# First pass of the expert search: one row number out early, the other fifteen in two halves of eight

### What does this kernel compute?

```python
def peer_ffn(h, w_q, sub_keys, u, v):
    q = (h @ w_q).reshape(B, S, PEER_HEADS, 2, PEER_D_KEY // 2)      # 8 heads, 2 halves of 128
    s = jnp.einsum('bshcd,hckd->bshck', q, sub_keys)                 # 128 key scores for each half
    s_top, i_top = lax.top_k(s, PEER_TOPK)                           # the best 16 of each half
    cand = s_top[..., 0, :, None] + s_top[..., 1, None, :]           # 256 pairs
    cand_idx = i_top[..., 0, :, None] * PEER_N_KEYS + i_top[..., 1, None, :]
    best_s, best_pos = lax.top_k(cand.reshape(B, S, PEER_HEADS, -1), PEER_TOPK)
    experts = jnp.take_along_axis(cand_idx..., best_pos, axis=-1)    # 16 experts of each head
    gate = jax.nn.softmax(best_s, axis=-1)
    ...
    act = gelu(einsum('btd,bthkd->bthk', hb, u[eb]))                 # a row of u for each
    return einsum('bthk,bthkd->btd', gb * act, v[eb])                # a row of v for each
```

### What was edited?

The key scores are read where they are in PSUM, not copied first. In the first pass, the two best of the first search give the best pair's row number at once, and it is written to a tile of its own (`first_expert`) that the first gather reads. The remaining numbers come in two halves: positions, grids and sums for the best eight, then the second search of eight pairs, then the same for those. The two grids of a pass are made by one operation each in place of two. The second pass makes all sixteen at once, with the same helpers. `expert_ready` counts four events in place of two, so the waits on it are renumbered; `turn_keys` of the first pass waits for the whole of it, as before.

```diff
@@ -228,6 +228,7 @@
         tri_short = sb("tri_short", P, BF16)
         gate = sb("gate", 64)
         expert, last_rows = sb("expert", EXPERTS, I32), sb("last_rows", QUARTERS, I32)
+        first_expert = sb("first_expert", 1, I32)
         dot, act_row, choice_gate = sb("dot", EXPERTS), sb("act_row", EXPERTS), sb("choice_gate", EXPERTS)
 
         bank = [ctx.enter_context(nc.psum_tensor(f"bank{i}", [P, 512], F32)) for i in range(8)]
@@ -739,7 +740,7 @@
 
             def turn_keys(p):
 
-                pe.wait_ge(ev("expert_ready"), p + 1)
+                pe.wait_ge(ev("expert_ready"), p + 3)
                 pe.transpose(bank[4][0:2 * TOPK, 2 * P:3 * P], keys, ident).then_inc(ev("keys_turned"), 1)
 
             def spread_ids(p):
@@ -879,8 +880,8 @@
             pool.dma_start(sub_keys[:, :], a["sub_keys"]).then_inc(ev("sub_keys_in"), 16)
             for m, (kind, e) in enumerate(gathers):
                 n = N_STREAM + m
-                if kind == "u" and e % TOPK == 0:
-                    pool.wait_ge(ev("expert_ready"), e // TOPK + 1)
+                if kind == "u" and e in (0, 1, 8, TOPK):
+                    pool.wait_ge(ev("expert_ready"), (0, 1, 8, TOPK).index(e) + 1)
                 if m < SLOTS:
                     pool.wait_ge(piece_used, n - SLOTS + 1)
                 else:
@@ -904,7 +905,7 @@
                         .then_inc(gathered[n % SLOTS], 16)
                 else:
                     pool.indirect_dma_start(slot_ap(n), None, a["peer_" + kind],
-                                            bass.IndirectOffsetOnAxis(ap=expert[:, e:e + 1], axis=0))\
+                                            bass.IndirectOffsetOnAxis(ap=first_expert[:, :] if m == 0 else expert[:, e:e + 1], axis=0))\
                         .then_inc(gathered[n % SLOTS], 16)
 
 
@@ -1543,12 +1544,13 @@
              .then_inc(ev("h2_ready"), 1)
 
 
-            sc, sc2, cand, cand2, eq, eq2 = (top[:, n * 256:(n + 1) * 256] for n in range(6))
+            sc2, cand, cand2 = (top[:, n * 256:(n + 1) * 256] for n in range(3))
+            same_place = top[:, 1024:1536]
             sv, sif = top[:, 1536:1568], top[:, 1568:1600]
             si = top[:, 1600:1632].bitcast(U32)
             best, pos = top[:, 1632:1648], top[:, 1648:1664].bitcast(U32)
-            pa, pb = top[:, 1664:1680].bitcast(U32), top[:, 1680:1696].bitcast(U32)
-            paf, pbf = top[:, 1696:1712], top[:, 1712:1728]
+            places = top[:, 1664:1696].bitcast(U32)
+            places_f = top[:, 1696:1728]
             key0, key1 = keys[:, 0:TOPK], keys[:, TOPK:2 * TOPK]
             mat = lambda x: x.rearrange("p (k a) -> p k a", k=TOPK)
             rows = lambda x: x.unsqueeze(2).broadcast_to([P, TOPK, TOPK])
@@ -1557,20 +1559,25 @@
             def best_keys(s):
                 v.wait_ge(ev("key_scores"), s + 1)
                 v.wait_ge(ev("iota_made"), 1)
-                st.apart(v.tensor_copy(sc, bank[5][:, 0:256]))
-                v.nop().then_inc(ev("key_scores_kept"), 1)
-                halves = [(sc[:, c * P:(c + 1) * P], sc2[:, c * P:(c + 1) * P], sv[:, c * 16:(c + 1) * 16],
+                halves = [(bank[5][:, c * P:(c + 1) * P], sc2[:, c * P:(c + 1) * P], sv[:, c * 16:(c + 1) * 16],
                            si[:, c * 16:(c + 1) * 16]) for c in range(2)]
 
                 for x, y, val, at in halves:
                     st.mark(v.max(val[:, 0:8], x))
                 st.wait()
                 v.nop(nofuse=True)
+                if s == 0:
+                    for x, y, val, at in halves:
+                        st.mark(v.max_index(at[:, 0:8], val[:, 0:8], x))
+                    st.wait()
+                    v.scalar_tensor_tensor(first_expert[:, :], si[:, 0:1], float(NKEY), si[:, TOPK:TOPK + 1], ALU.mult, ALU.add)\
+                     .then_inc(ev("expert_ready"), 1)
                 for x, y, val, at in halves:
-                    st.mark(v.max_index(at[:, 0:8], val[:, 0:8], x))
+                    if s > 0:
+                        st.mark(v.max_index(at[:, 0:8], val[:, 0:8], x))
                     st.mark(v.match_replace(y, val[:, 0:8], x, FLOOR))
                 st.wait()
-                v.nop(nofuse=True)
+                v.nop(nofuse=True).then_inc(ev("key_scores_kept"), 1)
                 for x, y, val, at in halves:
                     st.mark(v.max(val[:, 8:16], y))
                 st.wait()
@@ -1582,32 +1589,43 @@
                 v.nop(nofuse=True)
 
             def best_pairs():
+                st.mark(v.tensor_copy(sif, si))
                 st.apart(v.tensor_tensor(mat(cand), rows(sv[:, 0:16]), cols(sv[:, 16:32]), ALU.add))
-                st.mark(v.tensor_copy(sif, si))
                 st.apart(v.max(best[:, 0:8], cand))
-                st.mark(v.max_index(pos[:, 0:8], best[:, 0:8], cand))
+
+            def first_eight():
+                st(v.max_index(pos[:, 0:8], best[:, 0:8], cand))
+
+            def other_eight():
                 st.apart(v.match_replace(cand2, best[:, 0:8], cand, FLOOR))
                 st.apart(v.max(best[:, 8:16], cand2))
                 st(v.max_index(pos[:, 8:16], best[:, 8:16], cand2))
-                st.mark(v.tensor_scalar(pa, pos, 4, None, ALU.logical_shift_right))
-                st(v.tensor_scalar(pb, pos, 15, None, ALU.bitwise_and))
-                st.mark(v.tensor_copy(paf, pa))
-                st(v.tensor_copy(pbf, pb))
-
-            def experts_of(s):
-                both = ((paf, eq, key0), (pbf, eq2, key1))
-                for place_, e, _ in both:
-                    st.mark(v.tensor_tensor(mat(e), rows(place_), cols(iota16), ALU.is_equal))
-                st.wait()
-                for c, (_, e, _) in enumerate(both):
-                    st.mark(v.tensor_tensor(mat(e), mat(e), cols(sif[:, c * 16:(c + 1) * 16]), ALU.mult))
-                st.wait()
-                for _, e, key in both:
-                    st.mark(v.tensor_reduce(key, mat(e), AX.X, ALU.add))
-                st.wait()
-                v.scalar_tensor_tensor(expert[:, s * TOPK:(s + 1) * TOPK], key0, float(NKEY), key1, ALU.mult, ALU.add)\
-                 .then_inc(ev("expert_ready"), 1)
-                st(v.scalar_tensor_tensor(id_f[:, s * TOPK:(s + 1) * TOPK], key0, float(NKEY), key1, ALU.mult, ALU.add))
+
+            def experts_at(s, at, n):
+
+                sides = lambda x: x.rearrange("p (c k) -> p c k", c=2)[:, :, at:at + n]
+                wide = [P, 2, n, TOPK]
+                grid = same_place[:, 0:2 * n * TOPK].rearrange("p (c k a) -> p c k a", c=2, k=n)
+                st.mark(v.tensor_scalar(places[:, at:at + n], pos[:, at:at + n], 4, None, ALU.logical_shift_right))
+                st(v.tensor_scalar(places[:, TOPK + at:TOPK + at + n], pos[:, at:at + n], 15, None, ALU.bitwise_and))
+                st(v.tensor_copy(sides(places_f), sides(places)))
+                st(v.tensor_tensor(grid, sides(places_f).unsqueeze(3).broadcast_to(wide),
+                                   iota16.unsqueeze(1).unsqueeze(1).broadcast_to(wide), ALU.is_equal))
+                st(v.tensor_tensor(grid, grid, sif.rearrange("p (c a) -> p c a", c=2).unsqueeze(2).broadcast_to(wide), ALU.mult))
+                st(v.tensor_reduce(sides(keys), grid, AX.X, ALU.add))
+                k0, k1, out = key0[:, at:at + n], key1[:, at:at + n], slice(s * TOPK + at, s * TOPK + at + n)
+                v.scalar_tensor_tensor(expert[:, out], k0, float(NKEY), k1, ALU.mult, ALU.add).then_inc(ev("expert_ready"), 1)
+                st.mark(v.scalar_tensor_tensor(id_f[:, out], k0, float(NKEY), k1, ALU.mult, ALU.add))
+
+            def last_experts():
+
+                for q in range(QUARTERS):
+                    ins = v.tensor_scalar(last_rows[:, q:q + 1], id_f[:, EXPERTS - 1:EXPERTS], float(QUARTERS), float(q),
+                                          ALU.mult, ALU.add)
+                ins.then_inc(ev("last_rows_ready"), 1)
+
+            def gates_in(s):
+
                 g = choice_gate[:, s * TOPK:(s + 1) * TOPK]
                 v.tensor_scalar(g, best, best[:, 0:1], None, ALU.subtract).then_inc(ev("choice_in"), 1)
 
@@ -1620,16 +1638,10 @@
                 v.tensor_scalar(g, g, total, None, ALU.mult).then_inc(ev("gates_kept"), 1)
                 v.wait_ge(ev("gates_kept"), s + 1)
 
-            def last_experts():
-
-                for q in range(QUARTERS):
-                    ins = v.tensor_scalar(last_rows[:, q:q + 1], id_f[:, EXPERTS - 1:EXPERTS], float(QUARTERS), float(q),
-                                          ALU.mult, ALU.add)
-                ins.then_inc(ev("last_rows_ready"), 1)
-
             def low_ids(s):
 
                 ids = id_f[:, s * TOPK:(s + 1) * TOPK]
+                st.wait()
                 st.mark(v.tensor_scalar(id_low[:, s * TOPK:(s + 1) * TOPK], ids, float(NKEY * NKEY), None, ALU.subtract))
 
             def make_row_picks():
@@ -1677,11 +1689,6 @@
```

(18 more changed lines are left out.)

### What does the profiler show before the change?

How to read it: one execution, slowest core, us unless ns; L and a number is a source line. 1 busy time by engine, 2 the same in 40 slices (tenths; PEclk the granted TensorE clock), 3 DMA queues, 4 the chain that set the end, 5 groups by cost and what they waited for, 6 DMA issues and landing times.

```text
span 784.2 us, 11531 instructions; the slowest of 8 cores (780.4 to 784.2 us)
## 1 busy us (share of the span) xinstructions
PE 586.5 (75%) x4831; PEld 380.5 (49%) x4831; DVE 364.9 (47%) x659; ACT 266.6 (34%) x470; POOL 95.2 (12%) x84
## 2 busy tenths in 40 slices
PE   5699999999899999999877755555672365644446
PEld 3587878866568877887763200101221143322212
DVE  3934581525436674744431100002057976666552
ACT  3533231341325634322331100000111697755431
POOL 1200000000000000000000000000033563533222
PEclk9899999999999999999998765555665578577556
DMA  8999999999999999999999999999989999999996
GB/s 260 331 333 336 341 342 338 334 341 332 339 339 340 336 333 338 333 342 337 335 339 329 336 340 337 339 337 338 334 284 318 331 335 334 332 330 327 336 316 219
DMA packets 36690, 257.85 MB, mean 329 GB/s; under 512 B 4623, under 2 KB 4627, under 8 KB 5823
## 3 DMA queue, kind: packets, MB, share of 16 engines
q1 hardware_dynamic: 26784, 191.77, 72.5%
q0 software_dynamic: 9664, 64.81, 24.7%
q10 hardware_dynamic: 192, 0.55, 0.3%
HBM read 260.25 MB, written 0.26 MB: 332 GB/s over the span
## 4 chain that ended last, share of the span: by engine, by line
DMA 42%; PE 39%; ACT 8%; DVE 6%; issue 3%; POOL 1%; POOLq 0%; SPq 0%; DVEq 0%
PE bank L379 21%; PE bank L420 9%; DMA ring_sb<-peer_u,expert_sb 8%; DMA ring_sb<-w_wo 7%; DMA ring_sb<-w_bn 4%; DMA ring_sb<-w_wqa 3%; DMA ring_sb<-w_bs 3%; DMA ring_sb<-w_v 3%; DMA ring_sb<-peer_v,v_rows_sb 3%; ACT kT_sb L1148 3%; DMA ring_sb<-w_b 3%; DMA ring_sb<-w_x 2%; DMA ring_sb<-w_wink 2%; PE bank L396 2%; DMA tok_sb<-x 1%
## 5 line engine op out<-in xcount | busy, mean ns | idle before, releaser
L1230 DVE TENSOR_TENSOR ring_lo_sb<-ring_sb,w_hi_sb 128x2048 fp32r<-128x2048 f32 x44 | 100.8, 2290 | 172.3 <-ACT w_hi_sb L917 172.0
L917 ACT ACTIVATE w_hi_sb<-ring_sb 128x2048 fp32r<-128x2048 f32 x44 | 84.1, 1911 | 193.1 <-DMA ring_sb<-w_x 84.5
L420 PE MATMUL bank<-ring_sb,late_sb 128*32 128x512 f32 (+1 forms) x512 | 82.0, 768 | 52.1 <-DMA ring_sb<-w_wo 18.9
L813 PE MATMUL bank<-ring_sb,g_row_sb 128*32 128x256 f32 x496 | 55.1, 589 | 77.6 <-DVE g_row_sb L1677 40.1
L1689 DVE CUSTOM_DVE_ANT_0 ring_sb<-ring_sb,kT_sb 128x2048 f32<-128x2048 f32 x32 | 73.2, 2291 | 51.1 <-DMA ring_sb<-peer_u,expert_sb 50.9
L379 PEld LDWEIGHTS bank<-h_hi_sb,w_hi_sb 128*128 128x128 f32 x576 | 70.9, 190 | 37.5 <-issue 32.6
L379 PE MATMUL bank<-h_hi_sb,w_hi_sb 128*128 128x256 f32 x576 | 78.2, 288 | 9.3 <-ACT w_hi_sb L917 9.1
L379 PE MATMUL bank<-h_lo_sb,w_hi_sb 128*128 128x256 f32 x576 | 75.0, 283 | 0.0
L379 PE MATMUL bank<-h_hi_sb,ring_lo_sb 128*128 128x256 f32 x576 | 74.9, 283 | 0.0
L379 PEld LDWEIGHTS bank<-h_hi_sb,ring_lo_sb 128*128 128x128 f32 x576 | 71.7, 192 | 0.0
L379 PEld LDWEIGHTS bank<-h_lo_sb,w_hi_sb 128*128 128x128 f32 x576 | 71.7, 192 | 0.0
(11 more groups left out here) (287 smaller groups left out, 628.2 us busy)
## 6 DMA issues: line engine op xcount, KB each, us to landing
ring_sb<-w_mg SPq DMA_DIRECT2D x32, 1024.0 KB, 17.5
ring_sb<-w_q SPq DMA_DIRECT2D x16, 1024.0 KB, 13.3
ring_sb<-w_z SPq DMA_DIRECT2D x16, 1024.0 KB, 19.3
ring_sb<-w_x SPq DMA_DIRECT2D x16, 1024.0 KB, 17.1
ring_sb<-w_bn SPq DMA_DIRECT2D x16, 1024.0 KB, 23.4
ring_sb<-w_bs SPq DMA_DIRECT2D x16, 1024.0 KB, 26.4
ring_sb<-w_wo SPq DMA_DIRECT2D x16, 1024.0 KB, 26.8
ring_sb<-w_v SPq DMA_DIRECT2D x8, 1024.0 KB, 24.2
```

The costliest lines, as they stand in the source:

```text
L420: mm = pe.matmul(b[j * OWN:(j + 1) * OWN, 0:cols], lhs(kt), w[:, at:at + cols], start=(kt == 0), stop=(kt == KT - 1 and kind not in bias_r ...
L813: mm = pe.matmul(bank[h][j * OWN:(j + 1) * OWN, 0:S].rearrange("p (q c) -> p q c", q=2), pick_ap(e), by_block[:, h, j], start=False, stop= ...
L917: return act.activation(out, x, ACT.Copy)
L1230: v.tensor_tensor(lo_ap(n), slot_ap(n), hi_of(m).bitcast(F32), ALU.subtract).then_inc(lo_ready, 1)
```

### What were the times without the change?

| | us |
|---|---|
| time, median of 3 executions | 788.21 (787.01 to 789.34) |
| profiled execution, its time | 786.09 |
| its span, slowest core (6) | 784.2 (others from 780.4) |
| granted TensorE clock, mean of the cores | 0.798 to 0.816 |
| PE busy | 586.5 (75%) |
| DVE busy | 364.9 (47%) |
| ACT busy | 266.6 (34%) |
| POOL busy | 95.2 (12%) |
| DMA | 257.85 MB, mean 329 GB/s |

### What was expected?

It took DMA transfers to bound the kernel from the first gathers on; of a 3.2 us gap in them, 2.5 us would be filled, so 788.2 - 2.5 = 785.7 us, range 783.8 to 788.5.

### Did it help?

Change in run time: +0.66%.

| | before | changed |
|---|---|---|
| time, median of 16 executions, us | 788.62 (786.29 to 791.04) | 793.91 (790.3 to 813.84) |
| ratio | 1 | 1.0066 (95% interval 1.0047 to 1.0084) |
| span of the profiled execution, slowest core, us | 784.2 (core 6) | 794.3 (core 2) |
| DMA, mean over the span, GB/s | 329 | 324 |

The kernel became slower by 0.66%, some 5.2 us. The upper end, 813.84, is of an execution in which one die was slowed; the ratio, here and in the experiments, leaves such executions out, and so differs a little from the quotient of the medians.

What follows compares the result with a forecast made beforehand.

Steps and rivals of the forecast that it cites:

- transfers bind the kernel from the first gathers on: Between 700 and 760 us the DMA engines are 0.99 busy at 334 GB/s; saved VectorE or TensorE work counts only through earlier transfers.
- the hole (idle time of the DMA engines) at 576 to 584 us: Weights run out before the first gather is issued at 579.41; DMA engines 0.60 busy, worth 3.2 us.
- The fill of 2.5 us: Part of the 3.2 us at 576 to 584 us expected to be filled; the rest stays as gaps between engines.
- the first gather would go some 8.5 us sooner: First pass: first gather issued near 571 instead of 579.41, lying ready when the weights run out.
- the first eight numbers be ready 2.9 us sooner: First pass: 0.6, 1.6 and 1.1 us leave the path, about 0.4 us of waits and one operation come in.
- the gather behind the first go 3.7 us sooner: Second gather, released by the first eight numbers, issued near 577 instead of 580.74.
- since everything behind is bound by transfers, the end moves by as much: The 2.5 us filled before 584 us shorten the whole kernel equally, from 788.2 to 785.7 us.
- The way to the other side: Early gather delays last weight pieces by 3.1 us, then second pass's search and VectorE work: 790.7 us; slower given 0.09.
- The copy saved and the joined grids: First pass, before the gathers: copy 0.57 us with its gap; half of three grid steps 1.1 us off the path.
- the copy of the second pass: Second pass: the 0.6 us copy saved is not on the transfers' path and adds nothing.

### Why was the prediction wrong?

It forecast 785.7 us, a gain of 2.5, with a range to 788.5; the time was 793.91 us, a loss of about 5.2.

The main cause: the gathers issued early share the DMA engines with the last weight pieces of w_q, which came out about 10 us later (median over the cores 34.8 us behind the first pass's scores, before 25.3). VectorE's queue stood at a product that needs them for 16.2 us (median; before 0.8), with the rows to be consumed standing behind. So slots of the ring weren't freed, GpSimd couldn't issue, and the DMA engines ran dry from 600 to 640 us (mean share over the cores 0.851, before 0.990, or 5.6 us). With all gathers held back until the sixteen numbers were there, and all else as changed, the kernel took 1.0006 of the time of the kernel before, against 1.0061 on the same chip with them early; with three dot products moved ahead of VectorE's wait, the weights as late as in the changed kernel, it took 1.0009. So both links are shown: the early gathers, and what stands behind the late weights in VectorE's queue.

Point by point:

- That transfers bind the kernel from the first gathers on held, to about 1 us: 5.0 us more idle time of the DMA engines went with 5.2 us of time. On a second chip, against the kernel with all gathers late, 5.5 us went with 4.3, and with all gathers but the first held until the weights were used up 9.4 us went with 8.9.
- That the hole (idle time of the DMA engines) at 576 to 584 us was worth 3.2 us was read from one core, the slowest one of that execution, at a share of 0.60. Over the eight cores the shares were 0.60 to 1.00, mean 0.90, or 0.8 us, and the next slowest core had a span of 783.7 us against 784.2. So most of the gain foreseen wasn't there to be had, whatever came of the rest. The fill of 2.5 us became 0.6 us in the mean over 576 to 600.
- That the first gather would go some 8.5 us sooner, the first eight numbers be ready 2.9 us sooner and the gather behind the first go 3.7 us sooner held: measured from the scores or the start of the search, 8.6, 2.9 and 4.2 us.
- The step that failed is "since everything behind is bound by transfers, the end moves by as much". It took the gathers for work that fills idle engines and leaves the rest as it was. But the DMA engines were 0.96 busy in 576 to 600 us already, the early gathers shared them with the weights, and the last weight piece came 9.5 us later. What the DMA engines do first matters then: a weight piece holds up the second pass, a landed u row only waits.
- The way to the other side was named, the early gather holding back the last weight pieces and through them VectorE's queue, but priced at 2.5 us and at one gather's own 3.1 us of lateness, and given a chance of 0.09. One early gather alone made the last piece 6.5 us later, and all of them together 9.7 us, for a loss of 5.2 us. By the rate at the end (a weight packet each 0.65 us, where an engine moves one each 0.39 us) the last weights got little more than half of an engine, if they lay on one, which the trace doesn't tell. Each piece used then let the next gather out, beside the piece behind it.
- The copy saved and the joined grids bring nothing to the time: with VectorE's rewritten work alone and all gathers late, 1.0006 (0.9992 to 1.0019). For the copy of the second pass this was foreseen.

### What carries over to other kernels?

Before a transfer is started sooner, ask which other transfers it will share the engines with, and which of them is waited for first. If the older ones are on the critical path of an in-order queue and the new one isn't, starting it early can hold them back by more than its own length (here 6.5 us for one gather of 3.1). And where an engine will wait for a late transfer, put the work that frees buffers ahead of that wait (here 1.0061 became 1.0009). A hole seen on the slowest core of a profile should be looked for on the others before it is priced: if they lack it, filling it gains little more than brings that core back to the next slowest (here 784.2 against 783.7 us; an argument, not a run).

### What did the runs show of the hardware?

A nearly finished queue can drag on for long beside a full one: 23 packets of weights (0.16 MB) took 15 us while 590 packets of gathers went by, about one in 0.65 us, where one DMA engine moved a packet each 0.39 us. The last weights had been issued some 39 us before they were used.

The 16 DMA engines of a core don't finish a queue together. With all gathers but the first held back until the weights were used, their share fell from 0.91 to 0 over some 5 us on one core, in steps down to 0.16, and on another core it was 0.06, one engine of 16, at the end. That one lagging engine alone holds the remains while gathers run beside them was inferred from this and from the rate, not seen.

MAX8, FIND_INDEX8 and MATCH_REPLACE8 took the same time on scores in PSUM as on a copy in SBUF: 0.50 us for two MAX8 (0.49 before), 0.29 for an index search (0.28), 0.28 for a replacement (0.27). The copy of 0.42 us bought no faster search.
